# Hybrid decoder layer with a paged key and value cache: key pages in natural order, values in eight gathers per block, query blocks on ScalarE

## The edit

The key pages are loaded as they lie: partition p gets position p of the page. The positions that a quadrant's columns hold are then 32 r to 32 r + 31 in place of every fourth, so the values must come in another order: partition and quadrant r of a half ask for position 32 r + i of a page, which is a row of 2 KB on its own, and each block takes eight gathers of 128 indices with 2 KB a piece. DVE makes four columns of indices for one. The query blocks 2 to 7 are built by ACT inside its `sample(b)`, for block b+2, after the exponentials of block b; blocks 0 and 1 stay on POOL, whose wait for the replicas of the queries moves ahead of the fill of `qcur`.

```diff
-        ... rows_f = ..., area(A_CAT + 832, NB * 2)
+        ... rows_f = ..., area(A_CAT + 832, NB * 2, 4)
-        vidx, rowno, rowi = small(2 * NB).bitcast(I32), small(1), small(1).bitcast(I32)
+        vidx, rowno, rowi = small(2 * NB, 4).bitcast(I32), small(1), small(1).bitcast(I32)
@@ SP: keys(b)
                 for g in range(NPG):
-                    page = ck[bass.ds(at[g] * PAGE, PAGE), :].rearrange("(r q) c -> q r c", q=4)
-                    sp.dma_start(kbufs[KBUF[b]][:, g, :], page).then_inc(s_kin[KBUF[b]][g // 4], 16)
+                    sp.dma_start(kbufs[KBUF[b]][:, g, :], ck[bass.ds(at[g] * PAGE, PAGE), :]).then_inc(s_kin[KBUF[b]][g // 4], 16)
@@ POOL: values(b, ready)
-            cv = A["cache_v"][0].rearrange("n (r q) h d -> (n r) (q h d)", q=4)
+            cv = A["cache_v"][0].rearrange("n s h d -> (n s) (h d)")
                 for j in range(2):
-                    q.indirect_dma_start(out=vhalf[b % 3][j].rearrange("p q c -> p (q c)"), out_offset=None, in_=cv,
-                                         in_offset=bass.IndirectOffsetOnAxis(ap=vidx[:, 2 * b + j:2 * b + j + 1], axis=0),
-                                         bounds_check=32 * n_phys - 1, oob_is_err=False).then_inc(s_vin[b % 3], 16)
+                    for r in range(4):
+                        q.indirect_dma_start(out=vhalf[b % 3][j][:, r, :], out_offset=None, in_=cv,
+                                             in_offset=bass.IndirectOffsetOnAxis(ap=vidx[:, 2 * b + j, r:r + 1], axis=0),
+                                             bounds_check=PAGE * n_phys - 1, oob_is_err=False).then_inc(s_vin[b % 3], 16)
@@ POOL: query(b) and its calls
-                if b >= 2:
-                    q.wait_ge(s_sc, b - 1)
-                else:
-                    q.wait_ge(s_endc, 3)
+            q.wait_ge(s_endc, 3)
             for block_ in qcur:
                 pool_link(g.memset(block_, 0.0))
             row_scale(NT - 2)
-            query(2)
             for b in range(3, NB):
                 values(b, lambda: q.wait_ge(s_pvs, b - 2))
-                query(b)
@@ PE: sample_values(b)
-                pe.wait_ge(s_vin[b % 3], 32 * (b // 3 + 1))
+                pe.wait_ge(s_vin[b % 3], 16 * NPG * (b // 3 + 1))
@@ ACT
+            def query(b):
+                for r in range(4):
+                    a.activation(qcur[b % 2][:, :, :, SD * r:SD * r + SD].rearrange("p h c s -> p c h s"),
+                                 qrep[:, :, b * NH * SD:(b + 1) * NH * SD].rearrange("p c (h s) -> p c h s", s=SD), ACT.Copy,
+                                 scale=quadrant[:, r:r + 1]).then_inc(s_qc, 1)
+
             def sample(b):
                 ...
                 last.then_inc(s_exs, 1)
+                if b + 2 < NB:
+                    act.wait_ge(s_sc, b + 1)
+                    act.wait_ge(s_qc, 4 * b + 8)
+                    query(b + 2)
                 act.wait_ge(s_ptp, 2 * b + 2)
@@ DVE: the indices
-                link(v.tensor_scalar(rows_f[own, :], tab_f[own, :, r], 32.0, rowno[own, 0:1], ALU.mult, ALU.add))
+                link(v.tensor_scalar(rows_f[own, :, 0], tab_f[own, :, r], float(PAGE), rowno[own, 0:1], ALU.mult, ALU.add))
+            for r in range(1, 4):
+                link(v.tensor_scalar(rows_f[:, :, r], rows_f[:, :, 0], 32.0 * r, None, ALU.add))
             link(v.tensor_copy(vidx, rows_f))
```

More of the change, by code:

```diff
@@ L161, in build @@
         every = area(A_CAT + 368, NH, SD)
-        tab_in, tab_f, rows_f = area(A_CAT + 704, NB * 2, 4).bitcast(I32), area(A_CAT + 768, NB * 2, 4), area(A_CAT + 832, NB * 2)
+        tab_in, tab_f, rows_f = area(A_CAT + 704, NB * 2, 4).bitcast(I32), area(A_CAT + 768, NB * 2, 4), area(A_CAT + 832, NB * 2, 4)
         lamv = area(A_CAT + 432, 4, BLK)
```

## What the kernel has to compute

```python
k_past = cache_k[l, page_table].reshape(Bd, past, N_HEADS, 2, QK_DIM)
v_past = cache_v[l, page_table].reshape(Bd, past, N_HEADS, V_DIM)
# _attn_sample: two softmax maps per head, the second subtracted with weight lam
s_past = einsum('bqhmd,bkhmd->bhmqk', q, k_past) * scale
w = _diff_weights(concatenate([s_past, s_new], axis=-1), lam)
o = einsum('bhqk,bkhv->bqhv', w[..., :P], v_past) + einsum('bhqk,bkhv->bqhv', w[..., P:], v_new)
```

## The kernel as it stood

| | |
|---|---|
| median of 3 runs | 785.84 us (782.68 to 786.15) |
| the profiled execution | 783.12 us; span of its instructions 781.30 us |
| PE, DVE, ACT, POOL busy | 598.8, 281.8, 138.1, 109.2 us |
| moved by DMA | 186.94 MB, mean 239 GB/s |
| mean granted TensorE clock | 0.914 of 2.4 GHz |

### Profiler output for the unedited kernel

The page is one execution under the profiler, slowest core; times in us unless marked ns, Lnnn a source line. Parts: engine busy times, 40 slices in busy tenths (PEclk is TensorE's granted clock), DMA queues, the critical chain, the costliest instruction groups (busy, mean ns, idle before and its releaser), DMA issues.

```text
span 781.3 us, 10448 instructions
## 1 busy us (share of the span) xinstructions
PE 598.8 (77%) x3908; PEld 375.4 (48%) x3908; DVE 281.8 (36%) x627; ACT 138.1 (18%) x308; POOL 109.2 (14%) x170
## 2 busy tenths in 40 slices
PE   6999999979965222464399978899989867687764
PEld 5777674556643111232154554565656544353321
DVE  1561394175567131132335656411111100111156
ACT  2001721253321300000010000111111111111122
POOL 5000000201163022020101010221212112010000
PEclk9999999999988665677789987999999999999987
DMA  9330203252164657352515989599999999999773
GB/s 256 134 109 2 106 0 135 71 202 102 59 207 156 221 193 204 144 177 105 189 40 211 409 324 388 203 399 417 415 415 417 416 416 419 415 417 417 281 264 121
DMA packets 53693, 186.94 MB, mean 239 GB/s; under 512 B 9251, under 2 KB 13347, under 8 KB 42898
## 3 DMA queue, kind: packets, MB, share of 16 engines
q1 hardware_dynamic: 42816, 151.96, 50.8%
q0 software_dynamic: 8512, 29.01, 10.7%
q10 hardware_dynamic: 2322, 5.41, 1.7%
HBM read 176.84 MB, written 18.42 MB: 250 GB/s over the span
## 4 chain that ended last, share of the span: by engine, by line
PE 43%; SPq 37%; DMA 8%; issue 5%; DVE 4%; ACT 2%; POOL 0%; POOLq 0%; ACTq 0%; DVEq 0%
SPq L399 17%; PE ps L790 11%; SPq L433 6%; SPq L430 6%; PE ps L1128 5%; PE ps L987 5%; PE ps L839 4%; SPq L429 4%; PE ps L804 4%; PE ps L1151 3%; DMA arena<-in_w_down_e_dram 3%; SPq L386 2%; DMA arena<-in_cache_k_dram 2%; DMA arena<-y_rows 1%; PE ps L1048 1%
## 5 line engine op out<-in xcount | busy, mean ns | idle before, releaser
L1128 PE MATMUL ps<-arena 128*64 128x256 f32 x1088 | 122.5, 380 | 18.2 <-DMA arena<-in_w_up_e_dram 17.4
L1128 PEld LDWEIGHTS ps<-arena 128*64 128x64 f32 x1088 | 87.9, 137 | 57.6 <-DMA arena<-in_w_up_e_dram 18.4
L790 PE MATMUL ps<-arena 128*128 128x288 f32 x352 | 85.9, 407 | 0.1
L1858 DVE TENSOR_TENSOR arena<-ps,arena 128x128 f32<-128x128 f32 x34 | 9.9, 291 | 204.2 <-ACT arena L1382 204.2
L1151 PE MATMUL ps<-arena 128*64 128x512 f32 x272 | 62.1, 597 | 23.2 <-DMA arena<-in_w_down_e_dram 11.1
L1615 DVE STREAM_TRANSPOSE arena<-arena 128x512 f32<-128x512 f32 x64 | 40.3, 681 | 104.3 <-DMA arena<-in_cache_k_dram 104.1
L790 PEld LDWEIGHTS ps<-arena 128*128 128x128 f32 x352 | 66.7, 190 | 18.8 <-issue 0.5
L987 PE MATMUL ps<-arena 128*128 128x512 f32 x128 | 58.3, 601 | 0.0
L935 PE MATMUL ps<-arena 128*128 128x8 f32 x16 | 4.0, 325 | 66.9 <-DVE arena L1657 66.9
L1151 PEld LDWEIGHTS ps<-arena 128*64 128x64 f32 x272 | 21.5, 136 | 53.0 <-issue 53.0
L690 POOL DMA_INDIRECT y_rows<-arena x17 | 17.2, 1014 | 171.4 <-ACT arena L1389 170.5
(11 more groups left out here) (342 smaller groups left out, 760.2 us busy)
## 6 DMA issues: line engine op xcount, KB each, us to landing
arena<-in_w_gate_e_dram SPq DMA_DIRECT2D x34, 1024.0 KB, 15.7
arena<-in_w_up_e_dram SPq DMA_DIRECT2D x34, 1024.0 KB, 23.4
arena<-in_w_down_e_dram SPq DMA_DIRECT2D x34, 1024.0 KB, 24.7
arena<-in_cache_k_dram SPq DMA_DIRECT2D x64, 256.0 KB
arena<-in_w_in_dram SPq DMA_DIRECT2D x4, 2048.0 KB, 8.6
arena<-in_w_out_dram SPq DMA_DIRECT2D x2, 2048.0 KB, 25.5
x_rows<-arena ACTq DMA_DIRECT2D x8, 512.0 KB, 11.6
arena<-y_rows SPq DMA_DIRECT2D x4, 1024.0 KB, 8.6
```

Of the source, the lines that this page charges most:

```text
L790: last = mm(ps[:, b + h, 0:HALF], win[n % 2][:, k, m * P:(m + 1) * P], xT[:, k, h * HALF:(h + 1) * HALF], start=k == 0, stop=k == KD - 1)
L1128: last = mm(ps[fh * 64:fh * 64 + 64, u, 0:256], xTm[:, k, u * CAP:(u + 1) * CAP], gu[:, :, k, fh * P:(fh + 1) * P], start=k == 0, stop=k = ...
```

## Expected

Key pages on a quarter of the DMA engines bound the kernel. The stage takes 79.7 + 1.5 + 3.2 + 4.5 + 2 = 90.9 us instead of 168.4; 783.1 - 77.5, plus half of 2.7, gives 707 us, range 692 to 732.

## Timing with the edit

The kernel now needs 11.1% less time.

The changed kernel takes 697.5 us in the median of 4 runs (696.04 to 698.39), the kernel before 784.55 us in 4 runs beside it (782.68 to 786.15): ratio 0.8889, 95% interval 0.8859 to 0.892. The profiled execution took 696.81 us with a span of 695.1.

A forecast was written before the change was run, and what follows sets the result against it.

The forecast's parts named there:

- The cause: Key page loads: a page runs on four of sixteen DMA engines, from the 0.27 share and the first dimension 4.
- The periods: Mask to mask, blocks 0 to 7, without late keys: 11.6 + 9.4 + 11.9 + 10.5 + 36.3 = 79.7 us.
- added 3.2: Block 2's gathers on POOL delay the last row scaling; 3.2 us come through ahead of block 1's scores.
- late keys: Keys sharing DMA engines with gathers arrive late: 4.5 us taken, between 0 and 12.
- Rival 1: DMA rate becomes the bound; blocks 3 to 6 take about 15.5 us each: 718 to 722 us; chance 0.12.
- the clock: TensorE's clock drops after idling for keys, 3.5 us per low block: 2 us taken, between 0 and 14.
- The POOL terms: Row scalings queued behind the gathers of blocks 1 and 2 end later: 1.5 and 3.2 us come through.
- The signs: Expected: DMA share near 0.9, page issues 0.5 to 0.8 us, key waits under 15, masks some 90 apart, gathers 1.4 apart.
- The hidden gathers: Forty POOL gathers of blocks 3 to 7, 56 us at 1.4 each, cost nothing; cover some 25 us.
- rival 3: POOL's gathers run one after another, 2.6 us apart, a gain of 36: 747 us; chance 0.04.
- rival 4: Each POOL gather waits for the previous landing in full traffic, 4.5 + 0.3 us: 870 us, slower; chance 0.03.
- ScalarE's copies: Queries of blocks 2 to 7 as four ScalarE copies, at most 2.7 us a block: hidden; uncovered up to 16.

The follow-up runs named there:

- a_again: The changed kernel unedited, run again on one chip with three of the other runs: 699.02 us, ratio 0.8915.
- e3: The changed kernel with key pages taken at a stride of 32 positions (first dimension 32), value indices following: 697.68 us, ratio 0.8904.
- e8: The changed kernel with one small POOL operation behind each of the forty gathers of blocks 3 to 7: 697.22 us, ratio 0.8907.
- e9: The kernel before with only the key pages in natural order, values paired with other positions: 692.96 us, ratio 0.8845.
- e5: The changed kernel with half of block 1's gathers behind the first queries, block 2's behind the last row scaling: 693.87 us, ratio 0.8853.
- e10: The changed kernel with two small POOL operations behind each of the forty gathers of blocks 3 to 7: 721.17 us, ratio 0.9223.
- e1: The changed kernel with only the key pages' old pattern (first dimension 4) put back, value indices following: 779.91 us, ratio 0.9968.
- e4: The changed kernel with the queries of blocks 2 to 7 back on POOL behind eight gathers: 706.31 us, ratio 0.9031.

## Looking back

### Why the prediction was right, and where it was not

**The cause** was read rightly from two quantities, and the experiments with 4, 8, 32 and 128 as first dimension show it: the time goes with the number of engines, not with contiguity.

**The periods.** Predicted against measured: block 0 to 1 with its added 3.2, 14.8 against 14.36; 1 to 2, 9.4 against 9.08; 2 to 3, 11.9 against 11.23; 3 to 4, 10.5 against 8.75; 4 to 7, 36.3 against 37.05. That TensorE is late next from block 4 on shows in the projections back to back. Only block 3's period was off by more than 1 us: the 10.5 had a surcharge over 9.4 for scores that wait for the turned page, and these scores (at 276.84) waited 0.67 us, no longer than those at 251.65 did before.

**The two terms that the trace did not price.** For late keys the sum had 4.5 us, and no other single term missed by as much. DVE waited 2.2 us for keys, all of it in block 4, and no mask came later for it: from the scores of block 5 to its mask it took 5.42 us (287.86 to 293.28), and 5.43 in a_again, where DVE waited for no key. The step that failed is the rate: mixed traffic was put at 309 to 338 GB/s, but from 260 to 300 us pages and gathers, with output weights in the first 10 us, had 377 (362 in a_again). Rival 1, 15.5 us a block for blocks 3 to 6 because of that rate, is out by the same row; the blocks took 8.75 to 13.3. (The terms that it names, 8.7 + 2.3 + 3.2, add up to 14.2.)

For the clock the sum had 2. The low stretches lie ahead of blocks 0, 1 and 3, and so in the measured periods: the scores there took 3.64, 3.41 and 2.90 us. Before, those of block 0 had taken 3.64 too, and those of block 1 2.88; at the upper level they take 1.93. So the clock added 0.5 + 1.0 = 1.5 us. From 270.9 to 380.2 us the granted clock was 1.00. The prediction took the low clock ahead of block 0 for the trace of a stand for keys. The row of the kernel before shows a wait for DVE, which was turning pages that had arrived:

```profile
230.40 3.64 PE L927 MATMUL ps<-arena 128*32 128x256 f32 x32 [4.66 <-DVE arena L1615]
```

The changed kernel has the same wait of 4.66 us, and the same 3.64 us behind it.

**The account** for the profiled execution: the sum had 79.7 + 3.2 + 4.5 + 2 = 89.4 us from the mask of block 0 to that of block 7, measured are 80.5. Of the 8.9 us between them 4.5 are the keys, 0.5 the clock, and 3.9 the periods (82.9 predicted, 80.5 - 1.5 = 79.0 without the added low clock). Less 0.96 for block 0's mask (2.46 later instead of 1.5), this makes the 8.0 us by which the last mask came earlier than the sum had it (85.5 for 77.5). Another 0.7 was gained behind it. Half of the 2.7 us to the median was added as well; here the median stood 0.7 above the profiled execution.

That account belongs to one execution. The same kernel in a_again took 84.9 us from mask to mask, 12.84 for block 2 and 10.83 for block 3:

```profile
272.04 0.20 DVE L1662 TENSOR_TENSOR ps<-ps,arena 128x64 f32<-128x64 f32 x1
...
282.87 0.20 DVE L1662 TENSOR_TENSOR ps<-ps,arena 128x64 f32<-128x64 f32 x1
```

There the values of blocks 1 and 2 ran at a low clock, 3.45 and 3.60 us instead of 1.93; e3, e8 and e9, with 10.8 to 11.0 us for block 3, have such values of block 2 too. So the 10.5 for this block is of the right size in some executions, but by the clock and not by the turned page, and the clock's 2 us lie between the 1.5 here and, counted the same way, some 4 in a_again. Behind the last mask a_again took 376.0 us where the profiled execution took 378.1 (378.8 before), so that the times are within 1 us of each other (697.67 and 696.81).

**The POOL terms.** The row scalings behind the gathers were to let through 1.5 and 3.2 us, 4.7 together. Block 0's mask came 2.46 later, but 1.25 of this was there already when the first gather started (213.19 for 211.94) and is no effect of the gathers: from 166 to 172 us the granted clock was 0.79 in this execution, and in a_again, with 1.00 there, the first gather started at 211.65. Counted from the first gather, the masks of blocks 0 and 1 came 1.2 and 4.0 us later than before, for the 1.5 and 4.7 predicted. With gathers moved behind the scalings (e5) they came 0.0 and 0.6 later. This term stood nearly at its size.

**The signs.** Of those that the prediction named, page issues were faster than the 0.5 to 0.8 us given (0.33), and the masks closer than some 90 us (80.5); the others came as described.

**The hidden gathers** were hidden, but under a thinner cover than the 25 us given: the last one was issued at 308.38 us, landing took 6.8 in the median, and the values of block 7 began at 331.05, some 16 us later. From a spacing of 1.4 the 25 us would have lasted to 2.0 us; the point lies between 1.83 (e8) and 2.36 (e10), and by an estimate from their traces near 1.9: in e8 the last gather was issued 5.3 us ahead of the values of block 7, and in e10, where these values wait for it, the last one needed 3.5. The spacing itself was 1.31, not 1.4. Gathers did not wait for one another: the starts are 1.31 apart where landing takes 6.8, so some five (6.8 / 1.31) are under way at once, and rival 3's 2.6 us and rival 4's 4.8 are both out by that row. The Trainium skill, page "DMA: Bandwidth & Descriptors", section "Anatomy of one DMA — SWDGE (gpsimd) path", gives a fixed cost of some 2.0 us per DMA. Here it did not add up from gather to gather, and a gather took not the 2.6 us estimated from that page but 6.8 to land, in this traffic. The place that those rivals named is real, though: at 2.36 us e10 has TensorE wait there.

**ScalarE's copies** were bounded by 2.7 us a block and took 1.27, in a place where ScalarE then waits 4.2 to 6.5 us for TensorE in blocks 3 to 5:

```profile
297.17 1.27 ACT L1324 ACTIVATE arena<-arena 128x128 f32<-128x128 f32 x4
```

**What the prediction did not say** is that two parts of the change are no gain: without the new key order the gathers and the queries give 0.3% (e1), and with it they cost 5.5 us against the key order alone (e9), for they exist to keep values and keys on the same positions. The kernel with the stride of 32 has them as well (e3).

### What to carry to other kernels

When a load is late, compare the DMA share of a stretch in which it runs alone with that of another load of the same row size: a share that is a neat fraction of sixteen, equal to the first dimension of the pattern, points to the cause before anything is built; the runs with 4, 8 and 32 as first dimension then show it. Then look at what is queued behind the work that the repair adds: here the order on POOL was worth 3 to 5 us, and the place of the queries some 9. A cover that is only read off a trace should be tried with a dose whose own cost has been measured, and both sides of the point.

### What the runs showed of the hardware that was not expected

- Pages and gathers, with some output weights, moved 377 GB/s over 40 us (362 in a_again), and from 272 to 296 us, without these weights, 388; mostly pages, on all engines, moved 407 GB/s over 6 us. All are above the 338 of the input weights that the prediction took for the upper end.
- A gather of 128 indices cost POOL 1.03 us in the mean for pieces of 2 KB, and 0.99 to 1.14 for the four times larger pieces before.
- Issuing a page in natural order takes SP 0.33 us; with the stride of 32 it takes 0.54, the least that the stride of 4 took too, at the same time of the kernel:

```profile
L399 SPq DMA_DIRECT2D arena<-in_cache_k_dram x64: 537/538/2402, 151.3 to 297.0; - x64
```

- A wait of 4 us on TensorE cost more than itself: in e4 and e10 the products right behind such a wait took 3.6 us instead of 1.93, at a granted clock of 0.50, the 1.2 GHz level. A shorter wait does so in one execution and not in another: in block 2 TensorE waited 1.76 us for DVE in the profiled execution and 1.75 in a_again, and the values behind it took 1.93 and 3.45.
